# A hybrid layer: weight matrices stored panel by panel, and a row buffer claimed twelve rows later

### What is the reference?

```python
mod = silu(c) @ w_ada + b_ada                       # 2048 x 12288
h = layernorm(x) * (1 + sc1) + sh1
q, k, v, u = split(h @ w_in)                        # 2048 x 4096
attn = dilated_attention(rope(q), rope(k), v)
y = gelu(s5(u)); y = y * sigmoid(y @ w_glu + b_glu) # 1024 x 1024
x = layernorm(ALPHA * x + (1 + gt1) * (concat(rms(attn), rms(y)) @ w_out))
h2 = layernorm(x) * (1 + sc2) + sh2
s = scores(h2 @ w_qp, sub_keys)                     # 2048 x 2048
experts, gates = best 16 of each of 8 heads         # 128 of 16384 rows for each token
act = gelu(expert_u[experts] . h2)
x = layernorm(ALPHA * x + (1 + gt2) * sum(gates * act * expert_v[experts]))
```

### What does the change do?

The host stores each of the five matrices panel by panel: all that one partition reads of a panel lies together, in 16 KB (8 KB for w_glu) instead of 16 pieces of 1 KB that are a row of the matrix apart. The same bytes go to the same places on the chip. The relayout on the host is not in the device time. Apart from this, the fifth row buffer (`NB`) is open from r = 118 instead of 106.

```diff
         def panels_of(w, cols, rows=KD):
-            v = w.rearrange("(k p) n -> p k n", p=P)
-            return [(v[:, :, n:n + PC], rows) for n in cols]
+            v = w.rearrange("(n p) (k c) -> n p k c", p=P, c=PC)
+            return [(v[n // PC], rows) for n in cols]
...
-        QP = panels_of(w_qp.rearrange("l a b -> (l a) b"), range(0, PH * 2 * P, PC))
+        QP = panels_of(w_qp, range(0, PH * 2 * P, PC))
...
         OPEN = {0: (0, ITEMS), 1: (0, ITEMS), 2: (0, ITEMS), 3: (0, ITEMS),
-                NB: (106, ITEMS), NB + 1: (186, ITEMS), NB + 2: (0, 230), NB + 3: (62, 230)}
+                NB: (118, ITEMS), NB + 1: (186, ITEMS), NB + 2: (0, 230), NB + 3: (62, 230)}
...
+_PANELS = ('w_ada', 'w_in', 'w_glu', 'w_out', 'w_qp')
+
+def in_panels(w):
+    a = np.asarray(w)[0]
+    a = a.reshape(a.shape[0] // P, P, a.shape[1] // PC, PC).transpose(2, 1, 0, 3)
+    return np.ascontiguousarray(a).reshape(a.shape[0] * P, a.shape[2] * PC)
...
-        a = np.ascontiguousarray(inputs[name])
+        a = in_panels(inputs[name]) if name in _PANELS else np.ascontiguousarray(inputs[name])
```

More of the change, by code:

```diff
@@ L132, in panels_of @@
         def panels_of(w, cols, rows=KD):
-            v = w.rearrange("(k p) n -> p k n", p=P)
-            return [(v[:, :, n:n + PC], rows) for n in cols]
[L136 to L143, removed]
-        QP = panels_of(w_qp.rearrange("l a b -> (l a) b"), range(0, PH * 2 * P, PC))
+            v = w.rearrange("(n p) (k c) -> n p k c", p=P, c=PC)
+            return [(v[n // PC], rows) for n in cols]
+        ADA1 = panels_of(w_ada, range(0, 2 * D, PC))
+        UP = panels_of(w_in, range(3 * AW, 3 * AW + SW, PC))
+        ADA2 = panels_of(w_ada, range(2 * D, 6 * D, PC))
+        QKV = panels_of(w_in, range(0, 3 * AW, PC))
+        GLU = panels_of(w_glu, range(0, SW, PC), SC)
+        OUT = panels_of(w_out, range(0, D, PC))
+        QP = panels_of(w_qp, range(0, PH * 2 * P, PC))
         order = [("ada", n) for n in range(len(ADA1))]
```

### What did one profiled run look like?

The page is one execution under the profiler, slowest core; times in us unless marked ns, Lnnn a source line. Parts: engine busy times, 40 slices in busy tenths (PEclk is TensorE's granted clock), DMA queues, the critical chain, the costliest instruction groups (busy, mean ns, idle before and its releaser), DMA issues.

```text
span 3777.1 us, 30238 instructions
## 1 busy us (share of the span) xinstructions
PE 3297.7 (87%) x11390; PEld 2134.6 (57%) x11390; DVE 2446.6 (65%) x3688; ACT 368.1 (10%) x817; POOL 1320.5 (35%) x1003
## 2 busy tenths in 40 slices
PE   3898898898988699465999999999999999999990
PEld 3743333386654688333688888888844434434440
DVE  5437999926751439888569994444555565655668
ACT  0112222202221100200000000000000000000000
POOL 0004656601000013232117778888322232322232
PEclk9899989996559899787999999999999999999995
DMA  9632212248625778699689999999999999999995
GB/s 281 217 119 83 78 56 89 79 132 287 210 85 199 272 256 297 245 406 405 235 302 352 369 359 384 383 377 367 407 418 419 417 418 418 417 419 417 419 421 224
DMA packets 377936, 1108.41 MB, mean 293 GB/s; under 512 B 62864, under 2 KB 264128, under 8 KB 272448
## 3 DMA queue, kind: packets, MB, share of 16 engines
q0 software_dynamic: 119872, 574.80, 39.4%
q1 hardware_dynamic: 257920, 531.68, 39.1%
HBM read 1068.48 MB, written 37.93 MB: 293 GB/s over the span
## 4 chain that ended last, share of the span: by engine, by line
DMA 27%; PE 15%; DVE 12%; POOL 9%; issue 3%; another core or an unknown queue 1%; ACT 0%; DVEq 0%; POOLq 0%; PEldq 0%
DMA region_b<-in_expert_v,picks 19%; PE ps L1257 6%; POOL gmat L1423 6%; PE ps L1284 5%; DMA wring<-in_expert_v,picks 5%; PE ps L1306 3%; DVE area L1625 3%; DMA wring<-in_w_qp 2%; DVE region_b L1608 2%; POOL region_b L1416 2%; DVE small L1485 1%; DMA region_b<-in_expert_u,picks 1%; POOL wring L1416 0%; DVE area L1608 0%
## 5 line engine op out<-in xcount | busy, mean ns | idle before, releaser
L1306 PE MATMUL ps<-area,wring 128*128 128x256 f32 x4096 | 884.3, 379 | 0.6 <-ACT resid L1357 0.6
L1306 PEld LDWEIGHTS ps<-area,wring 128*128 128x128 f32 x4096 | 778.2, 190 | 106.5 <-ACT resid L1357 0.8
L1625 DVE SCALAR_TENSOR_TENSOR area<-region_b,small,area 128x2048 f32<-128x2048 f32 x167 | 392.7, 2352 | 287.1 <-DMA region_b<-in_expert_v,picks 284.9
L1318 PE MATMUL ps<-wring 128*128 128x512 f32 x1024 | 451.2, 603 | 32.0 <-DVE wring L1656 23.0
L1318 PE MATMUL ps<-wring,area 128*128 128x512 f32 x1024 | 446.6, 599 | 19.2 <-DVE area L1656 19.2
L1423 POOL DMA_INDIRECT gmat<-small,picks x256 | 404.9, 1582 | 108.6 <-issue 77.8
L1416 POOL DMA_INDIRECT region_b<-in_expert_u,picks x163 | 185.2, 1136 | 649.3 <-DVE picks L1569 351.6
L1608 DVE CUSTOM_DVE_ANT_0 region_b<-region_b,ps 128x2048 f32<-128x2048 f32 x131 | 298.6, 2286 | 135.9 <-DMA region_b<-in_expert_u,picks 135.4
L1416 POOL DMA_INDIRECT region_b<-in_expert_v,picks x170 | 210.7, 1239 | 487.1 <-DVE area L1625 463.6
L1318 PEld LDWEIGHTS ps<-wring 128*128 128x128 f32 x1024 | 197.7, 194 | 284.9 <-issue 247.6
L1318 PEld LDWEIGHTS ps<-wring,area 128*128 128x128 f32 x1024 | 196.4, 192 | 269.1 <-issue 246.3
(11 more groups left out here) (286 smaller groups left out, 3567.0 us busy)
## 6 DMA issues: line engine op xcount, KB each, us to landing
wring<-in_expert_ut SPq DMA_DIRECT2D x128, 1024.0 KB, 8.0
wring<-in_expert_v SPq DMA_DIRECT2D x128, 1024.0 KB, 9.1
wring<-in_w_ada SPq DMA_DIRECT2D x48, 2048.0 KB, 9.4
wring<-in_w_in SPq DMA_DIRECT2D x16, 2048.0 KB, 9.3
wring<-in_w_out SPq DMA_DIRECT2D x16, 2048.0 KB, 9.0
wring<-in_w_qp SPq DMA_DIRECT2D x16, 2048.0 KB, 26.7
gmat<-zero POOLq DMA_DIRECT2D x16, 1024.0 KB, 16.2
resid<-in_x SPq DMA_DIRECT2D x8, 1024.0 KB, 12.5
```

The costliest lines, as they stand in the source:

```text
L1306: mm = pe.matmul(ps[:, 4 + a % 4, 0:DT], w[:, k, :], h2T_rest[:, k, P:3 * P], start=(k == 0), stop=(k == KD - 1))
L1318: mm = pe.matmul(ps[:, n, :], piece[q % KEEP][:, j, P * (n // 4):P * (n // 4 + 1)], stream[i % NSTREAM][:, 512 * (n % 4):512 * (n % 4 + 1) ...
L1625: ins = dve.scalar_tensor_tensor(a, gather_buf[b], coef[:, s:s + 1], a, ALU.mult, ALU.add)
```

### How long did it take before?

| what | value |
|---|---|
| time, median of 3 runs | 3779.24 us (3779.12 to 3783.33) |
| the profiled execution's own time | 3779.21 us, span 3777.1 us |
| busy: TensorE, VectorE, GpSimd, ScalarE | 87%, 65%, 35%, 10% of the span |
| moved by the DMA engines | 1108.41 MB, mean 293 GB/s |
| packets: all, under 2 KB | 377936, 264128 |
| w_ada panels | 0 to 190 us, fillers up to 1100 us |
| tile 0: w_out, w_qp panels | 1196 to 1364 us |
| tiles 1 to 3: w_out panels | 1364 to 1535 us |
| tiles 1 to 3: w_qp panels | 1594 to 1859 us, DMA 0.88 busy at 348 GB/s |
| TensorE over all of expert_u begins | 1859 us |
| DMA busy share from 2100 us to 3700 us | 1.01 to 1.05 |

### What did the forecast say?

The change was taken to act only where panels are late, mostly in the last w_qp stage, where TensorE's lateness delays VectorE. 18 + 10 + 60 = 88 us gave 3691 us, 8 in 10 within 3640 to 3742.

### What happened to the run time?

Faster: a run takes 2.7% less time than it did.

| | before | after |
|---|---|---|
| time, median | 3779.18 us | 3677.84 us (3676.44 to 3682.16) |
| ratio to before, 95% interval | | 0.9731 (0.9714 to 0.9748) |
| span of the profiled execution | 3777.1 us | 3675.9 us |
| packets | 377936 | 190032 |
| first w_out panel on TensorE | 1195.8 us | 1178.7 us |

The kernel is 101 us faster. First the stretches (columns as in the earlier trace rows), after the change: the first 100 us, a part of the last w_qp stage, the last stage.

What follows compares the result with a forecast made beforehand.

Steps and rivals of the forecast that it cites:

- Start: First 190 us: cheaper panels take 18 us off VectorE's w_ada wait; from 190 to 1260 us nothing is gained.
- Tile 0: Tile 0's w_qp wait of 13.8 us shrinks by 10 us.
- The last w_qp stage: TensorE's late panels cost VectorE 75 us there; longer runs give panels a larger share against gathers, gaining 60 us.
- The claim at row 118: Claiming the fifth row buffer at 118 keeps gathers flowing in the last w_qp stage; no separate size given.
- Behind it: After the last w_qp stage, gathers and expert tiles start 60 us earlier, same bytes at 419 GB/s, to the end.
- The strongest way to the other side: Panels take DMA time from gathers, VectorE reaches row 104 over 75 us later, end about 3795 us; slower had 0.03.

### Why the time fell by 101 us, and what the prediction had right

The main cause: on the DMA engines the queue of the weight panels and the queue of the row gathers took turns piece by piece (5941 packets against 5938 in 120 us). With 1 KB pieces against rows of 8 KB the panels got 50 of 411 GB/s, a 2 MB panel every 42 us, while TensorE works through one in 22.5 us. With 16 KB pieces TensorE waits for no w_qp panel. Two runs isolate the length of the pieces: panels stored as compact blocks and read in 1 KB pieces took 3776.4 us, in 2 KB pieces 3699.7 us, against 3677.8 us in 16 KB pieces. And with w_qp alone in 16 KB pieces the kernel took 3703.2 us, 78 of the 101 us.

The Trainium skill, "DMA: Bandwidth & Descriptors", section "Queues, rings and completion order", says that each engine takes turns between the queues that have work, a whole packet at a time, and puts a typical packet at 9 to 17 descriptors. On the turns the trace agrees. On their length it does not, if a descriptor is one such piece. The equal counts do not decide this, as they would also come out with nine pieces of each queue a turn, but the order of the packets does. Of the 5280 gather rows of those 120 us, 94% have a panel's piece that starts 2 to 6 ns before their end, and 15% have another row that does, where chance alone gives 19%. So here the measurement decides: one piece a turn.

Point by point:

- *Start: 18 us from cheaper panels by 190 us, and nothing from there to 1260 us.* The first w_out panel came 17.2 us earlier, but that the sum fits is luck. By the first w_in panel only 9.4 us were won, and 9.7 us by 846 us; the rest, 7.5 us, came in the last 17 w_ada panels, where nothing was forecast. The 18 us took the whole first stretch for 1 KB pieces and let it rise from 307 to 415 GB/s per busy time. It rose to 357 (300 GB/s at 0.84): from 10 to 90 us 10720 of 27951 packets were under 512 B, and their number did not change. With compact panels in 1 KB pieces w_out began at 1192 us, 3 us earlier than before, in 2 KB pieces at 1184 us, 12 us earlier, so most of it goes with the length. No gathers run there, and in the first stretch no second queue carries a load: there it is the lower rate of short pieces by itself (last section). Beside the last w_ada panels GpSimd's queue writes zeros in 4 KB pieces; how much of the 7.5 us is the rate and how much the turns is open.
- *Tile 0: its wait of 13.8 us for w_qp shrinks by 10 us.* Too small: the part from its first w_out panel to that of tiles 1 to 3 became 17.4 us shorter. All of the wait went, and so did 3.4 us of slower matmuls behind the two waits (two blocks of 32, 5.17 and 5.71 us, that now take 3.74 each).
- *The last w_qp stage: 60 of the 75 us that VectorE loses.* Right in mechanism and size. TensorE gained 82.5 us in it: 74.2 us of waits, and most of the rest in the matmuls behind them (from 1595 to 1750 us the granted clock rose from 0.80 to 1.00). VectorE is what counts, and it reached row 104 at 1784.4 us before and at 1767.3 us after, only 17.1 us earlier although the stage began 34.6 us earlier. The panels' new share is taken from the gathers, which fell from 360 to 327 GB/s (1640 to 1760 us before, 1600 to 1680 us after), and costs 17.5 us. From there VectorE lost 45.0 us less on the row of the fifth buffer (`NB`) and 30.4 us less on the gates. 45.0 + 30.4 - 17.5 = 57.9 us; with the 34.6 us that is 92.5, and GpSimd's first gate scatter came 92.7 us earlier.
- *The claim at row 118 keeps the gathers flowing.* Wrong as a part of the gain. The later claim alone gave 3780.8 us, a ratio of 1.0003: GpSimd's 60.7 us became 6.3, but VectorE's 45.0 us only moved into the wait for the gates (30.4 to 78.5 us). With the panels and the claim back at 106 the kernel took 3679.1 us against 3677.8, since GpSimd then comes to row 106 when the buffer is already free.
- *Behind it the shift reaches the end with the same bytes, at 419 GB/s.* The shift did, but with fewer bytes: the last gate scatter came 93.6 us earlier, the end 101.2. TensorE, 117.1 us earlier in expert_u, was 23.5 us further ahead than the scatters, at 6.9 us for one expert_u tile of 1 MB some 3.4 tiles. From the last scatter to the end the DMA engines moved 454.1 MB before and 451.0 MB after; by estimate the 3.1 MB are 7.5 us at 418 GB/s, for 7.6 seen.
- *The strongest way to the other side: panels take so much from the gathers that VectorE is late by more than 75 us.* The effect was there, with 17.5 us.

So 88 us were forecast and 101.2 measured. The steps that missed in size are the first 190 us (18 for 9.4 us), the stretch behind them (nothing for 7.7 us), tile 0's term (10 for 17.4 us), and the end, where nothing was added and 8 us came; the first two cancel, and the w_qp stage was 2 us too high. The step that was wrong in kind, the claim, carried no number of its own.

By matrix: with only w_qp in panels the kernel took 3703.2 us. The other 68 panels bring the last 23 to 25 us, of which 17 ahead of the first w_out panel and about 9 at one w_out panel of tiles 1 to 3 that meets tile 0's gathers.

### What carries over to other kernels?

Where two queues compete for the DMA engines as here, count packets and not bytes: each queue's rate went with the length of its contiguous pieces, and the bulk load in 1 KB pieces beside 8 KB rows got an eighth. Make the pieces long enough that this share covers the need (2 KB nearly did, with 90 GB/s, and 16 KB did). And an engine's gain is worth what the slowest chain behind it lets through: 82.5 us on TensorE were 58 us on VectorE, as the panels' share came out of the gathers'.

### What did the runs show of the hardware?

Short pieces were slower with no other queue at work, too. Four w_out loads, before from 1200 to 1230 us, then after from 1183 to 1213 us, in 40 slices each:

```profile
GB/s 0 0 0 0 0 0 0 0 0 154 205 319 374 384 378 345 348 254 26 177 287 365 384 375 348 350 348 187 20 218 285 385 388 365 348 350 343 100 57 218
```

```profile
GB/s 0 0 0 0 0 0 0 0 0 328 109 371 393 415 437 437 306 22 175 197 153 415 437 415 437 437 131 0 240 131 262 415 415 415 459 415 44 0 306 87
```

1 KB pieces settle at about 348 GB/s, 16 KB pieces at 415 to 437. Beside the gathers the total hardly changed (411 GB/s before, 422 after): what changed there was who got it.

The issue of a load blocked, too. The w_qp loads of the last stage, before and after (SyncE's time for one issue, min/median/max in ns):

```profile
L179 SPq DMA_DIRECT2D wring<-in_w_qp x6: 384/25965/42207, 1616.8 to 1771.0; - x6
```

```profile
L177 SPq DMA_DIRECT2D wring<-in_w_qp x7: 327/328/433, 1543.7 to 1672.3; - x7
```

Before, SyncE was held up to 42.2 us by one issue, and whatever it had to issue next with it; after, 0.4 us at most. It held up nothing else here, and whether this costs by itself was not tried.
